# A decoder layer with a mixture of experts: weight pieces of 8 KB, four output buffers, an earlier x, and two output tiles run step by step together

## Chip, core and metric

The kernel runs on one core of one Trainium2 chip. The metric is the device time of one execution in microseconds (us). An execution has a span, from the first to the last instruction that the profiler saw, and a time, which is a little longer.

## What is computed

One layer of a decoder on 512 tokens of width 1024, all in float32. The part that the change touches is the end of the first sub-layer and all of the second:

```python
x = _layer_norm(ALPHA * x + gate1 * (y @ w_out[l]), ln1_g[l], ln1_b[l])
u = x * (1.0 + scale2) + shift2
# router: softmax over 16 experts, one group of 4 is chosen, then its top 2
h = jax.nn.silu(jnp.einsum('td,edf->tef', t, w_gate)) * jnp.einsum('td,edf->tef', t, w_up)
h = h * combine[..., None]
out = jnp.einsum('tef,efd->td', h, w_down)
x = _layer_norm(ALPHA * x + gate2 * f, ln2_g[l], ln2_b[l])
```

There are 16 experts, each with a gate and an up matrix of 1024 x 512 and a down matrix of 512 x 1024: 4 MB and 2 MB, 6 MB an expert, 96 MB in all. All 16 are read, whatever the routing.

## The kernel before

**Projections.** 42 column tiles of the input projection go through TensorE (PE), each weight split by ACT and DVE into a high and a low part. `uh` and `ul`, the two parts of the modulated input, are in the memory region `R_U`, the queries `q_sb` in `R_Q`, `yb` in `R_Y`. The last step makes y and its parts `yh` and `yl`; the semaphore `y_lo` counts its 8 pieces.

**Output projection.** `out_tile(t)` multiplies y by w_out for 128 tokens: 8 steps k of 6 matmuls (three products for each of two halves of 512 columns; lines 1411 to 1413). Each step k reads `woh[k]` and `wol[k]`, 8 KB per partition together, and each tile reads all of them. PE's order, written out by hand, is tile 0, tile 1, `to_router(0)`, tile 2, `logit_parts(0)`, `to_router(1)`, `logits(0)`, tile 3, and the rest of the router. After each tile DVE (lines 1053 to 1067) multiplies by gate1, adds `x1` (x again, 4 loads), takes the moments, normalises and writes `u2`, which ACT stores to DRAM and PE transposes (line 1381) for the router's logits. The first DVE operation (line 1053) waits for all four loads of `x1`, which SP issues once `y_lo` is 8, since `x1` lies over `q_sb`.

**Routing.** DVE ranks the logits and gives each expert a row of blocks of 32 tokens. The given inputs route 1, 2, 1, 1, 3, 2, 5, 3, 2, 1, 2, 2, 3, 5, 3 and 4 blocks to experts 0 to 15, 40 in all.

**Expert loop.** Block b: POOL gathers its tokens (128 rows of 1 KB of `u2_d`) into `xring`, PE transposes them, `gate_up(b)` makes 64 matmuls (line 1482), ACT the silu (line 786), DVE the product (1189), PE transposes h (1472), and `down(b)` makes 32 matmuls (1493) into `bank[3]`. In PE's order, `gate_up(b)` stands ahead of `down(b - 1)`. ACT copies the result into one of two buffers `ysb` (`y_out`, line 797) and stores it (line 799) to `y_d`: 128 rows of 1 KB, seen as 4 x 32 x 256. Ahead of the copy ACT waits until the store that last used the buffer has landed (`y_st`). ACT's order is `gated(b)`, `x_columns(b + 1)`, `y_out(b - 1)`, and `down(b)` waits until `y_out(b - 1)` has emptied the bank (`y_ev`).

**Weights of experts.** Three slots hold the experts' matrices; SP loads them (lines 387 and 392) in pieces of 1 MB: two halves of gate and up, two of down. Expert e + 3 goes into the slot of e: gate and up once the last `gate_up` of e is done (`gu_ps`), down once its last `down` is done (`d_ps`). A half of gate or up is four rows of 2 KB for each of 128 partitions, from rows 128 apart; a half of down two rows of 4 KB. Slot 0 (`R_U`, `R_Y`) is filled in two parts, half of gate and up after the projections, the rest behind the loads of `x1`; slot 1 (over w_out) when tile 3 is done; slot 2 when the logits are.

**Queues.** Transfers issued by SP run in the queue q1, those of ACT in q10, those of POOL in q0, all on the same 16 DMA engines. When the loop ends, POOL gathers each token's two results from `y_d` and ACT and DVE finish the layer.

Of the kernel before, what the change touches and what calls it, by code (L numbers as in the profile page):

```python
# [16 lines left out]
P = 128  # L17
# [89 lines left out]
def hybrid_layer(nc, x, c, ada_w, ada_b, w_in, attn_sink, rel_bias, conv_w, conv_b, lru_wa, lru_ba,  # L107
# [9 lines left out]
    y_d = dram("y_d", [(NBLK + 1) * SUB, D])  # L117

    ctx = ExitStack()
    with ctx:  # L120
# [138 lines left out]
        x1, _ = at(R_Q, "x1", [P, NT, D])  # L259
# [49 lines left out]
        assert R_Z + 48 * KB <= R_T + 16 * KB  # L309
# [10 lines left out]
        ysb = []  # L320
        for i in range(2):
            t_, o = at(o, f"ysb{i}", [P, 256])
            ysb.append(t_)
# [8 lines left out]
        fin = [[at(R_U + 12 * KB * i + 4 * KB * j, f"fin{i}{j}", [P, D])[0] for j in range(3)] for i in range(NT)]  # L332
# [9 lines left out]
        def sem(name):  # L342
# [18 lines left out]
        y_st = [sem(f"y_st{i}") for i in range(2)]  # L361
# [7 lines left out]
            mod2_raw mod2_row wout_ps ln_sqrt_in ln_sqrt x1_done u2_done u2T_ps u2T_sb part_ps part_sb logits_ps  # L369
# [26 lines left out]
        def _(sp):  # L396
# [61 lines left out]
            sp.dma_start(a2r[:, :], row_of(3)).then_inc(rows_in, 16)  # L458
            sp.dma_start(b2r[:, :], row_of(1)).then_inc(rows_in, 16)
# [12 lines left out]
            load_down(sp, 1, 1)  # L472

# [35 lines left out]
        def _(pool):  # L509
# [5 lines left out]
            for n in range(NA2):  # L515
                j, half = n // 2, n % 2
                if n == A2_BUFS:
# [10 lines left out]
                    pool.dma_start(rw[:, :, 0:NE], router_w.rearrange("(k p) e -> p k e", p=P)).then_inc(late_in, 16)  # L528
# [11 lines left out]
            pool.dma_start(y_d[(NBLK - 3) * SUB:(NBLK + 1) * SUB, :], zrow[:, :]).then_inc(S["y_zero"], 16)  # L540
            pool.wait_ge(S["y_zero"], 16 * 8)
# [28 lines left out]
            for q in y_st:  # L570
                pool.wait_ge(q, ((nblk + 1) // 2) * 16 + 16)
# [10 lines left out]
        def _(act):  # L582
# [23 lines left out]
            def split(t):  # L606
# [195 lines left out]
            gated(0)
            x_columns(1)
            gated(1)
            x_columns(2)
            y_out(0, 0, 16)
# [435 lines left out]
        def _(pe):  # L1242
# [172 lines left out]
            def out_tile(t):  # L1415
# [3 lines left out]
                if t >= 2:  # L1419
                    pe.wait_ge(S["fin_n"], t - 1)  # L1420
# [129 lines left out]
```

## Time and profile before

| | us |
|---|---|
| median of 3 runs | 803.24 (801.51 to 806.11) |
| the profiled execution, its time | 802.2 |
| its span | 800.0 |
| PE busy with matmuls in the span | 654.3 |
| first matmul of block 0 starts | 460.24 |
| the last store of y is issued | 758.25 |

The profile comes from one execution. A row of waits names the engine and line that waited, what it waited for, the total, how many times, and the longest. A timeline row has the start, the duration, the engine, the line, the operation and in brackets the idle time ahead of it with what ended it. DMA rows count packets; a packet is one contiguous piece, and those under 512 B are the 4-byte writes that signal the end of a transfer.

### The profile page before, as it was taken

How to read it: one execution, taken by the hardware profiler on the slowest of the kernel's cores; microseconds unless marked ns; L12 is line 12 of the kernel's file. 1: busy time of each engine (PE TensorE's matmuls, PEld its weight loads, DVE VectorE, ACT ScalarE, POOL GpSimd, SP SyncE). 2: the span in 40 equal slices, each digit the busy share in tenths (PEclk: the TensorE clock that was granted, in tenths of full speed). 3: DMA queues.
4: the chain of work that ended last, by engine and by line, in shares of the span. 5: the costliest groups of instructions: out<-in, count | busy, mean ns of one | idle time of the engine just before them, and what ended most of it. 6: DMA issues, size and time to landing. Idle time of an engine off the chain costs nothing.

```text
span 800.0 us, 15178 instructions
## 1 busy us (share of the span) xinstructions
PE 654.3 (82%) x5985; PEld 423.9 (53%) x5986; DVE 341.1 (43%) x657; ACT 251.0 (31%) x522; POOL 97.2 (12%) x184
## 2 busy tenths in 40 slices
PE   0799999999987999999895297979997769999800
PEld 0376666777755777777683144434553334555400
DVE  0355554587888776757545632000110000111148
ACT  0334433747454655545013011111111111111144
POOL 0221000200000000000000231211221111222230
PEclk9999999999989999999996589898998798999955
DMA  9999766461312232237918999999998999982162
GB/s 303 377 282 317 246 237 210 154 215 55 103 54 67 72 90 63 79 106 257 373 53 300 395 346 401 398 353 365 344 341 320 382 329 389 343 307 75 43 215 105
DMA packets 110033, 189.37 MB, mean 237 GB/s; under 512 B 4968, under 2 KB 57416, under 8 KB 106928
## 3 DMA queue, kind: packets, MB, share of 16 engines
q1 hardware_dynamic: 96288, 149.05, 53.4%
q0 software_dynamic: 7264, 31.87, 11.2%
q10 hardware_dynamic: 6448, 8.00, 2.8%
q8 instruction: 22, 0.36, 0.2%
q14 instruction: 11, 0.09, 0.0%
HBM read 175.23 MB, written 13.67 MB: 236 GB/s over the span
## 4 chain that ended last, share of the span: by engine, by line
PE 48%; DMA 18%; DVE 13%; SPq 11%; ACT 5%; issue 4%; POOL 0%; ACTq 0%; POOLq 0%; DVEq 0%
PE psum L1482 11%; DMA wu<-in_moe_w_up_dram 9%; SPq L387 7%; PE psum L1290 6%; DMA raw<-in_w_in_dram 6%; PE psum L1291 6%; PE psum L1292 6%; PE psum L1493 6%; SPq L392 2%; PE psum L1256 2%; SPq L401 1%; PE psum L1333 1%; DMA x<-in_x_dram 1%; PE psum L1465 1%; ACT ssb L729 1%
## 5 line engine op out<-in xcount | busy, mean ns | idle before, releaser
L1482 PE MATMUL psum<-wg,xs 128*32 128x256 f32 x1280 | 158.9, 402 | 27.2 <-DMA wu<-in_moe_w_up_dram 25.3
L1482 PE MATMUL psum<-wu,xs 128*32 128x256 f32 x1280 | 158.3, 402 | 0.0
L1290 PE MATMUL psum<-uh,whi 128*128 128x512 f32 x336 | 137.8, 410 | 1.6 <-DVE wlo L875 1.5
L1291 PE MATMUL psum<-ul,whi 128*128 128x512 f32 x336 | 131.2, 391 | 0.0
L1292 PE MATMUL psum<-uh,wlo 128*128 128x512 f32 x336 | 131.1, 390 | 0.0
L1482 PEld LDWEIGHTS psum<-wg,xs 128*32 128x32 f32 x1280 | 75.1, 114 | 86.3 <-DMA wu<-in_moe_w_up_dram 28.9
L1189 DVE TENSOR_TENSOR h_sb<-psum,hsil 64x256 f32<-64x256 f32 x40 | 17.1, 427 | 187.0 <-ACT hsil L786 187.0
L875 DVE TENSOR_TENSOR wlo<-raw,whi 128x1024 fp32r<-128x1024 f32 x42 | 51.4, 1224 | 69.1 <-ACT whi L613 68.9
L1493 PE MATMUL psum<-wd,hT 128*32 128x256 f32 x1280 | 78.6, 387 | 0.4 <-DVE hT L1193 0.4
L1290 PEld LDWEIGHTS psum<-uh,whi 128*128 128x128 f32 x336 | 63.4, 189 | 22.8 <-issue 7.4
L786 ACT ACTIVATE hsil<-psum 64x256 f32<-64x256 f32 x40 | 15.1, 376 | 187.0 <-PE psum L1482 187.0
L1482 PEld LDWEIGHTS psum<-wu,xs 128*32 128x32 f32 x1280 | 73.6, 114 | 0.0
L1291 PEld LDWEIGHTS psum<-ul,whi 128*128 128x128 f32 x336 | 63.4, 189 | 13.8 <-issue 1.9
L1292 PEld LDWEIGHTS psum<-uh,wlo 128*128 128x128 f32 x336 | 63.2, 188 | 13.6
L1493 PEld LDWEIGHTS psum<-wd,hT 128*32 128x32 f32 x1280 | 37.8, 111 | 29.4 <-issue 8.4
L613 ACT ACTIVATE whi<-raw 128x1024 fp32r<-128x1024 f32 x42 | 44.1, 1053 | 22.1 <-DMA raw<-in_w_in_dram 22.1
L548 POOL DMA_INDIRECT xring<-u_d,idn x44 | 43.7, 993 | 36.3 <-POOL idn L564 28.1
L1193 DVE COPY hT<-psum 128x128 f32<-128x128 f32 x40 | 11.7, 292 | 76.6 <-PE psum L1472 76.6
L563 POOL COPY xgs<-xring 128x256 f32<-128x256 f32 x42 | 16.9, 401 | 201.2 <-PE psum L1465 103.0
L552 POOL COPY idn<-idx 128x1 uint32<-128x1 uint32 x2 | 0.6, 321 | 296.7 <-DVE idx L1179 296.7
L729 ACT ACTIVATE ssb<-ssb,negm 128x256 f32<-128x256 f32 (+1 forms) x64 | 30.0, 469 | 20.7 <-DVE sm L973 20.6
L797 ACT ACTIVATE ysb<-psum 128x256 f32<-128x256 f32 x40 | 15.4, 384 | 63.4 <-PE psum L1493 63.4
(258 smaller groups left out, 833.1 us busy)
## 6 DMA issues: line engine op xcount, KB each, us to landing
wg<-in_moe_w_gate_dram SPq DMA_DIRECT2D x32, 1024.0 KB, 13.7
wu<-in_moe_w_up_dram SPq DMA_DIRECT2D x32, 1024.0 KB, 17.3
wd<-in_moe_w_down_dram SPq DMA_DIRECT2D x32, 1024.0 KB, 15.1
raw<-in_w_in_dram SPq DMA_DIRECT2D x42, 512.0 KB, 3.9
ada<-in_ada_w_dram POOLq DMA_DIRECT2D x16, 1024.0 KB, 6.8
ada<-in_ada_w_dram SPq DMA_DIRECT2D x8, 1024.0 KB, 17.4
y_d<-ysb ACTq DMA_DIRECT2D x40, 128.0 KB
y_d<-zrow POOLq DMA_DIRECT2D x8, 512.0 KB, 6.4
```

Of the source, the lines that this page charges most:

```text
L387: sp.dma_start(wgu[slot][m][:, ks, :], v[e][:, ks, :]).then_inc(gu_in[slot][half], 16)
L548: pool.indirect_dma_start(xring[par][:, :], None, u2_g, bass.IndirectOffsetOnAxis(ap=idn[par][:, 0:1], axis=0)).then_inc(gath[par], 16)
L563: pool.tensor_copy(xgs[:, :], xring[par][:, :]).then_inc(S["xgs_rdy"], 1)
L613: A(whi[t % 3][:, :, :], raw[t % 3][:, :].rearrange("p (k n) -> p k n", k=KT), ACT.Copy)\
L729: A(v, v, ACT.Exp, bias=negm[:, n % 4, 2 * a + b:2 * a + b + 1], accum_out=rsum[:, n % 4, 2 * a + b:2 * a + b + 1]).then_inc(S["exp_done"], 1)
L875: V.tensor_tensor(wlo[t % 3][:, :, :], r3, whi[t % 3][:, :, :].bitcast(F32), ALU.subtract)\
L1189: V.tensor_tensor(h_sb[64:128, :], psum[64:128, 0, 0:256], hsil[64:128, :], ALU.mult).then_inc(S["h_done_m"], 1)
L1290: mmul(bank[s % 2], h[:, k, :], uh[:, k, :], start=(k == 0), stop=False)
L1291: mmul(bank[s % 2], h[:, k, :], ul[:, k, :], start=False, stop=False)
L1292: ins = mmul(bank[s % 2], l[:, k, :], uh[:, k, :], start=False, stop=(k == KT - 1))
L1482: ins = mmul(psum[32 * g:32 * g + 32, 0, 0:256], xs[:, k % 2, k // 2, :], wgu[slot][g // 2][:, k, (g % 2) * 256:(g % 2) * 256 + 256], star ...
L1493: ins = mmul(psum[32 * g:32 * g + 32, 3, 0:256], hT[:, k % 2, k // 2, :], wdn[slot][:, k, g * 256:(g + 1) * 256], start=(k == 0), stop=(k ...
```

## The change

1. Gate and up are cut by `(p k)` in place of `(k p)`: partition p holds rows 8p to 8p + 7, so a half is one piece of 8 KB per partition. Down is cut so that its half is one piece of 8 KB too. To match, DVE writes `u2` with its columns permuted (8 elements, 512 bytes apart, for each p), `rw` is cut as the gate matrix is, and the transpose of h reads every second column.
2. Four buffers `ysb`, four semaphores `y_st`, ACT's loop unrolled by 4.
3. `x1` lies in `R_U`, free once the last projection is done, and is loaded then. The first half of expert 0's gate and up now waits for `y_lo` with the rest of expert 0.
4. Output tiles 2 and 3 run together: for each k up to 5 both tiles' six matmuls, with the router's work between steps; then steps 6 and 7 of tile 2, then those of tile 3. After each k the semaphore `wo_used` lets SP load one of six pieces of expert 1 over `woh[k]` and `wol[k]`.

```diff
-        x1, _ = at(R_Q, "x1", [P, NT, D])
+        x1, _ = at(R_U, "x1", [P, NT, D])
...
-        for i, o_ in enumerate((R_U, R_Z, R_B)):
-            wgu.append([at(o_ + 16 * KB * m, f"w{'gu'[m]}{i}", [P, KT, FF])[0] for m in range(2)])
-            wdn.append(at(o_ + 32 * KB, f"wd{i}", [P, FT, D])[0])
+        for i, homes in enumerate(((R_Q, R_U + 16 * KB, R_Y), (R_Z, R_Z + 16 * KB, R_T), (R_B, R_W, R_W + 16 * KB))):
+            wgu.append([at(homes[m], f"w{'gu'[m]}{i}", [P, KT, FF])[0] for m in range(2)])
+            wdn.append(at(homes[2], f"wd{i}", [P, FT, D])[0])
...
+        ysb = [at(R_W + 32 * KB + KB * i, f"ysb{i}", [P, 256])[0] for i in range(4)]
...
-        wg_v = moe_w_gate[0].rearrange("e (k p) f -> e p k f", p=P)
-        wu_v = moe_w_up[0].rearrange("e (k p) f -> e p k f", p=P)
-        wd_v = moe_w_down[0].rearrange("e (k p) n -> e p k n", p=P)
+        wg_v = moe_w_gate[0].rearrange("e (p k) f -> e p k f", p=P)
+        wu_v = moe_w_up[0].rearrange("e (p k) f -> e p k f", p=P)
+        wd_v = moe_w_down[0].rearrange("e (a p c) n -> e p a c n", p=P, c=2)
...
-            load_gate_up(sp, 0, 0, 0)
-            sp.wait_ge(S["y_lo"], KT)
             for t in range(NT):
                 sp.dma_start(x1[:, t, :], x[0, t * P:(t + 1) * P, :]).then_inc(x1_in, 16)
-
+                if t == 0:
+                    sp.dma_start(a2r[:, :], row_of(3)).then_inc(rows_in, 16)
+                    sp.dma_start(b2r[:, :], row_of(1)).then_inc(rows_in, 16)
+            sp.wait_ge(S["y_lo"], KT)
+            load_gate_up(sp, 0, 0, 0)
             load_gate_up(sp, 0, 0, 1)
             load_down(sp, 0, 0)
+            for n in range(6):
+                sp.wait_ge(S["wo_used"], n + 1)
+                ks = slice(4 * (n % 2), 4 * (n % 2) + 4)
+                if n < 4:
+                    sp.dma_start(wgu[1][n // 2][:, ks, :], (wg_v, wu_v)[n // 2][1][:, ks, :]).then_inc(gu_in[1][n % 2], 16)
+                else:
+                    load_down_half(sp, 1, 1, n - 4)
             sp.wait_ge(S["wout_ps"], 2 * NT)
...
-            load_gate_up(sp, 1, 1, 0)
-            load_gate_up(sp, 1, 1, 1)
-            load_down(sp, 1, 1)
...
-            with act.Fori(2, nblk, 2) as b:
-                gated(b)
-                x_columns(b + 1)
-                y_out(b - 1, 1, b * 8)
-                gated(b + 1)
-                x_columns(b + 2)
-                y_out(b, 0, b * 8 + 16)
...
+            with act.Fori(4, nblk, 4) as b:
+                for j in range(4):
+                    gated(b + j)
+                    x_columns(b + (j + 1))
+                    if j == 0:
+                        y_out(b - 1, 3, b * 4)
+                    else:
+                        y_out(b + (j - 1), j - 1, b * 4 + 16)
...
-                V.scalar_tensor_tensor(u2[t % 2][:, :], zt[:, :], rstd[:, t:t + 1], b2r[:, :], ALU.mult, ALU.add)\
-                    .then_inc(S["u2_done"], 1)
+                V.scalar_tensor_tensor(u2[t % 2][:, :].rearrange("t (k p) -> t p k", k=KT), by_k(zt), rstd[:, t:t + 1],
+                                       by_k(b2r), ALU.mult, ALU.add).then_inc(S["u2_done"], 1)
...
-            out_tile(2)
-            logit_parts(0)
-            to_router(1)
-            logits(0)
-            out_tile(3)
-            logit_parts(1)
+            pe.wait_ge(S["fin_n"], 2)
+            for k in range(6):
+                for t in (2, 3):
+                    for n in range(2):
+                        ins = out_product(t, n, k)
+                ins.then_inc(S["wo_used"], 1)
+                if k == 1:
+                    logit_parts(0)
+                if k == 3:
+                    to_router(1)
+                    logits(0)
+                if k == 5:
+                    logit_parts(1)
+            for t in (2, 3):
+                for k in (6, 7):
+                    for n in range(2):
+                        ins = out_product(t, n, k)
+                ins.then_inc(S["wout_ps"], 2)
+            logits(1)
             to_router(2)
-            logits(1)
```

How the change moves PE's work is seen in its order of instructions. Before, behind tile 1 (woh_125 to woh_139 are w_out's eight steps, a matmul into psum; u_0 and u_1 are the two buffers `u2`), tile 2 runs through all steps, then the router's work stands, then tile 3 begins:

```order
L1381 MATMUL psum<-cst,u_0_145 128x128 [waits u2_done]
...
L1411 MATMUL psum<-woh_125,yh 128x512 [waits fin_n]
...
L1394 MATMUL psum<-u2T_147,rw_sb 32x128 [waits u2T_sb,late_in]
...
L1381 MATMUL psum<-cst,u_1_146 128x128 [waits u2T_sb,u2_done]
...
L1402 MATMUL psum<-rbr_sb,ones 128x16 [waits part_sb]
L1403 MATMUL psum<-cst,lgT 128x16
L1411 MATMUL psum<-woh_125,yh 128x512 [waits fin_n]
```

After the change the same place reads so:

```order
L1389 MATMUL psum<-cst,u_0_145 128x128 [waits u2_done]
...
L1419 MATMUL psum<-woh_125,yh 128x512 [waits fin_n]
...
L1419 MATMUL psum<-woh_127,yh 128x512
...
L1402 MATMUL psum<-u2T_147,rw_sb 32x128 [waits u2T_sb,late_in]
...
L1419 MATMUL psum<-woh_129,yh 128x512
...
L1389 MATMUL psum<-cst,u_1_146 128x128 [waits u2T_sb,u2_done]
...
L1410 MATMUL psum<-rbr_sb,ones 128x16 [waits part_sb]
L1411 MATMUL psum<-cst,lgT 128x16
```

There is one wait for DVE's first operation (`fin_n`) in place of two, each step's matmuls stand twice (for tiles 2 and 3), and the logits' matmuls stand between steps.

SP's queue before, from the last projection's rows to the first refill (row_142 and row_143 are the factors `a2r` and `b2r`, x_150 is `x1`, and wg_186, wu_187 and wd_188 slot 0, the next three numbers slot 1):

```order
L458 DMA row_142<-mod_d 128x1024 [waits proj_ps]
...
L387 DMA wg_186<-in_moe_w_gate_dram 128x4x512
L387 DMA wu_187<-in_moe_w_up_dram 128x4x512
L463 DMA x_150<-in_x_dram 128x1024 [waits y_lo]
...
L392 DMA wd_188<-in_moe_w_down_dram 128x2x1024 x2
L468 DMA iota<-in_consts_dram 128x192 [waits wout_ps]
L469 DMA gate2r<-mod_d 128x1024
L387 DMA wg_189<-in_moe_w_gate_dram 128x4x512
```

And after:

```order
L459 DMA x_150<-in_x_dram 128x1024 [waits proj_ps]
L461 DMA row_142<-mod_d 128x1024
L462 DMA row_143<-mod_d 128x1024
L459 DMA x_150<-in_x_dram 128x1024 x3
L385 DMA wg_186<-in_moe_w_gate_dram 128x2048 [waits y_lo]
...
L388 DMA wd_188<-in_moe_w_down_dram 128x2048 x2
L471 DMA wg_189<-in_moe_w_gate_dram 128x2048 [waits wo_used] x2
L471 DMA wu_190<-in_moe_w_up_dram 128x2048 [waits wo_used] x2
L388 DMA wd_191<-in_moe_w_down_dram 128x2048 [waits wo_used] x2
L475 DMA iota<-in_consts_dram 128x192 [waits wout_ps]
```

The loads of x moved ahead of the wait for `y_lo` and all of expert 0 behind it, expert 1 moved from behind tile 3 to between its steps, and each piece is a run of 2048 elements where it was 4 of 512 or 2 of 1024.

## Rows read from the trace of the kernel before

**Rows 1.** The page: span, busy times, DMA busy in tenths by slices of 20 us
```profile
span 800.0 us, 15178 instructions
...
PE 654.3 (82%) x5985; PEld 423.9 (53%) x5986; DVE 341.1 (43%) x657; ACT 251.0 (31%) x522; POOL 97.2 (12%) x184
...
DMA  9999766461312232237918999999998999982162
```

**Rows 2.** Stretches: busy us of engines (x instructions), granted clock, DMA share, GB/s
```profile
370.10:392.20 22.10, 22.04 (x96) 17.91 (x96) 9.73 (x12) 5.25 (x6) 0.00 (x0) 1.00 1.00 376
...
410.50:422.10 11.60, 11.60 (x56) 9.40 (x60) 5.12 (x7) 0.95 (x3) 0.00 (x0) 1.00 0.11 45
466.00:542.00 76.00, 61.29 (x943) 32.56 (x940) 14.91 (x26) 11.08 (x29) 14.93 (x30) 0.94 1.00 374
```

**Rows 3.** Waits of the whole run: us in total, times, longest us
```profile
PEld psum L1482 <- DMA wu<-in_moe_w_up_dram: 28.9, 8, 5.8
...
PE psum L1482 <- DMA wu<-in_moe_w_up_dram: 25.3, 8, 5.3
...
DVE row L1053 <- DMA x<-in_x_dram: 11.4, 1, 11.4
```

**Rows 4.** Chain that ended last, start us and us: two stretches of the expert loop
```profile
483.81 17.66 DMA wu<-in_moe_w_up_dram
...
743.04 3.59 PE psum L1482 x64
...
749.13 2.92 PE psum L1482 x49
```

**Rows 5.** DMA packets: 21 to 26, 450 to 456, 439 to 443 us
```profile
DMA packets 289, 2.11 MB, mean 421 GB/s; under 512 B 32, under 2 KB 32, under 8 KB 32
...
DMA packets 1164, 2.32 MB, mean 386 GB/s; under 512 B 33, under 2 KB 33, under 8 KB 1164
...
DMA packets 423, 1.64 MB, mean 410 GB/s; under 512 B 18, under 2 KB 18, under 8 KB 423
```

**Rows 6.** DMA queues 11 to 15 us: packets, MB, share of 16 engines
```profile
q1 hardware_dynamic: 165, 1.21, 87.8%
q10 hardware_dynamic: 165, 0.15, 13.5%
```

**Rows 7.** Queue q10 (stores): 567 to 569, 563 to 565, 739.4 to 740.4 us
```profile
q10 hardware_dynamic: 66, 0.07, 9.5%
...
q10 hardware_dynamic: 37, 0.04, 5.3%
...
q10 hardware_dynamic: 93, 0.09, 26.3%
```

**Rows 8.** Timeline of ACT, stores of y: the 15th, the 28th, the last
```profile
580.38 0.56 ACTq L799 DMA_DIRECT2D y_d<-ysb  x1
...
687.77 0.55 ACTq L799 DMA_DIRECT2D y_d<-ysb  x1
...
758.25 0.55 ACTq L799 DMA_DIRECT2D y_d<-ysb  x1
```

**Rows 9.** Timeline of SP: first refill of expert 3 and of expert 9
```profile
466.42 0.40 SPq L387 DMA_DIRECT2D wg<-in_moe_w_gate_dram  x1
...
573.79 0.38 SPq L387 DMA_DIRECT2D wg<-in_moe_w_gate_dram  x1
```

**Rows 10.** Timeline of PE: transposes of tiles 0 and 3, first expert block
```profile
395.30 1.09 PE L1381 MATMUL psum<-cst,u 128*128 128x128 f32 x8 [3.16 <-DVE u L1067]
...
429.10 1.97 PE L1381 MATMUL psum<-cst,u 128*128 128x128 f32 x8 [4.16 <-DVE u L1067]
...
460.24 0.64 PE L1482 MATMUL psum<-wg,xs 128*32 128x256 f32 x2 [0.47 <-ACT xs L790]
```

**Rows 11.** Timeline of DVE, first and last operation after output tile 0
```profile
388.36 1.23 DVE L1053 TENSOR_TENSOR row<-psum,row 128x1024 f32<-128x1024 f32 x1 [11.39 <-DMA x<-in_x_dram]
...
393.96 1.29 DVE L1067 SCALAR_TENSOR_TENSOR u<-row,rstd,row 128x1024 f32<-128x1024 f32 x1
```

More of the change, by code:

```diff
@@ L305, in hybrid_layer @@
         wgu, wdn = [], []
[L306 to L309 removed]
+        for i, homes in enumerate(((R_Q, R_U + 16 * KB, R_Y), (R_Z, R_Z + 16 * KB, R_T), (R_B, R_W, R_W + 16 * KB))):
+            wgu.append([at(homes[m], f"w{'gu'[m]}{i}", [P, KT, FF])[0] for m in range(2)])
+            wdn.append(at(homes[2], f"wd{i}", [P, FT, D])[0])
+        assert R_Z + 32 * KB == R_T and R_B + 16 * KB == R_W
         o = R_T + 16 * KB
@@ L319, in hybrid_layer @@
         hT, o = at(o, "hT", [P, 2, 2, SUB])
[L320 to L323, printed above, removed]
+        ysb = [at(R_W + 32 * KB + KB * i, f"ysb{i}", [P, 256])[0] for i in range(4)]
         gate2r, o = at(o, "gate2r", [P, D])
@@ L331, in hybrid_layer @@
         fsum = small("fsum", [P, NT, 3])
-        fin = [[at(R_U + 12 * KB * i + 4 * KB * j, f"fin{i}{j}", [P, D])[0] for j in range(3)] for i in range(NT)]
+        fin = [[at(home + 4 * KB * i, f"fin{i}{j}", [P, D])[0] for j, home in enumerate((R_Q, R_U + 16 * KB, R_Y))]
+               for i in range(NT)]
         psum = ctx.enter_context(nc.psum_tensor("psum", [P, 8, 512], F32))
@@ L360, in hybrid_layer @@
         u2_st = [sem(f"u2_st{i}") for i in range(2)]
-        y_st = [sem(f"y_st{i}") for i in range(2)]
+        y_st = [sem(f"y_st{i}") for i in range(4)]
         out_st = sem("out_st")
@@ L539, in _ @@
                 pool.dma_start(y_d[(NE + 4 * n) * SUB:(NE + 4 * n) * SUB + P, :], zrow[:, :]).then_inc(S["y_zero"], 16)
-            pool.dma_start(y_d[(NBLK - 3) * SUB:(NBLK + 1) * SUB, :], zrow[:, :]).then_inc(S["y_zero"], 16)
-            pool.wait_ge(S["y_zero"], 16 * 8)
+            for b, n in ((NBLK - 3, 4), (NBLK + 1, 3)):
+                pool.dma_start(y_d[b * SUB:(b + n) * SUB, :], zrow[0:n * SUB, :]).then_inc(S["y_zero"], 16)
+            pool.wait_ge(S["y_zero"], 16 * 9)
             for q in u2_st:
@@ L791, in x_columns, with y_out @@
                     .then_inc(S["xs_rdy"], 1)
-            def y_out(b, par, stored):
+            def y_out(b, q, stored):
                 act.wait_ge(S["d_ps"], b + 1)
-                act.wait_ge(y_st[par], stored)
-                A(ysb[par][:, :], bank[3][:, 0:256], ACT.Copy).then_inc(S["y_ev"], 1)
+                act.wait_ge(y_st[q], stored)
+                A(ysb[q][:, :], bank[3][:, 0:256], ACT.Copy).then_inc(S["y_ev"], 1)
                 act.wait_ge(S["y_ev"], b + 2)
-                act.dma_start(y_v[:, bass.ds(b * SUB, SUB), :], ysb[par][:, :]).then_inc(y_st[par], 16)
+                act.dma_start(y_v[:, bass.ds(b * SUB, SUB), :], ysb[q][:, :]).then_inc(y_st[q], 16)
             x_columns(0)
[L802 to L806, printed above, removed]
+            for b in range(4):
+                gated(b)
+                x_columns(b + 1)
+                if b >= 1:
+                    y_out(b - 1, b - 1, 16)
             act.wait_ge(S["ctrl_done"], 1)
             nblk = act.value_load(ctrl[0:1, NUM:NUM + 1], min_val=NE, max_val=NBLK)
-            with act.Fori(2, nblk, 2) as b:
-                gated(b)
-                x_columns(b + 1)
-                y_out(b - 1, 1, b * 8)
-                gated(b + 1)
-                x_columns(b + 2)
-                y_out(b, 0, b * 8 + 16)
-            pairs = (nblk + 1) // 2
-            y_out(pairs * 2 - 1, 1, pairs * 16)
+            with act.Fori(4, nblk, 4) as b:
[6 more added lines that the diff above has]
+                        y_out(b + (j - 1), j - 1, b * 4 + 16)
+            quads = (nblk + 3) // 4
+            y_out(quads * 4 - 1, 3, quads * 16)
             def weigh(t):
@@ L1042, in _, with by_k @@
                         .then_inc(S["y_lo"], 1)
+            def by_k(row):
+                return row[:, :].rearrange("t (p k) -> t p k", k=KT)
             dve.wait_ge(rows_in, 16 * 3)
@@ L1471, in h_transpose @@
                 for c in range(2):
-                    ins = nc.tensor.transpose(bank[2][:, c * 64:(c + 1) * 64], h_sb[64:128, c * P:(c + 1) * P],
+                    ins = nc.tensor.transpose(bank[2][:, c * 64:(c + 1) * 64], h_sb[64:128, bass.ds(c, P, 2)],
                                               ident[64:128, 64:128])
@@ L1526, in _ @@
             for done in ("gu_ps", "xT_m_ps", "d_ps"):
-                pe.sem_inc(S[done], 1)
+                pe.sem_inc(S[done], 3)
 _INS = ["x", "c", "ada_w", "ada_b", "w_in", "attn_sink", "rel_bias", "conv_w", "conv_b", "lru_wa", "lru_ba",
```

19 lines of the change are left out of this document (8 added, 11 removed).

## The prediction

> **What bounds the kernel now.** I read the page first [rows 1]: PE is busy 82% of the 800.0 us, but the DMA engines are full from about 430 to 700 us as well. So I cut the span into stretches. In the output projection PE is never idle inside a tile (96 matmuls in 22.1 us, 0.23 us each), while DMA is nearly idle beside tile 3 (45 GB/s) [rows 2]. In the first part of the expert loop, 466 to 542 us, DMA is at 1.00 and PE has idle time. The waits say for what: PE's longest are for the experts' weights, 25.3 us as matmuls see it and 28.9 as weight loads see it (the same 8 waits), and DVE waited once, 11.4 us, for x [rows 3]. The chain shows such a wait (17.66 us on `wu`) and, late in the loop, the pace that PE keeps without one: a block every 749.13 - 743.04 = 6.09 us [rows 4]. The loop takes 758.25 - 460.24 = 298 us [rows 8, 10] where 40 x 6.09 = 244; of the 54 us between, 27 are those waits, and the rest is what surrounds them (PE resumes at 1.2 GHz, it passes from expert to expert). So the loop is bound by PE and DMA by turns: its price is the times at which weights land, and what else is on the DMA engines.
>
> **What each piece costs on a DMA engine.** With 16 engines busy, 257 pieces of 8 KB pass in 5 us, 1131 of 2 KB in 6, 405 of 4 KB in 4 [rows 5]: per engine 0.311, 0.085 and 0.158 us each. An expert is 128 pieces of 2 KB and 32 of 4 KB per engine, 15.9 us, and becomes 48 of 8 KB, 14.9 us. That is the gain: 1.0 us an expert.
>
> The stores of y share those engines, but not all 16. A lone store moves 93 packets of 1 KB in 1 us at 26.3% of 16 engines [rows 7] (its last row): four engines, 0.045 us a packet, so 32 packets or 1.44 us on each of the four. These four set the landing of all weights: 3 experts and the gate and up of a fourth (58.6 us), 9 stores (13) and about 3 us of gathers make 75 of the 76 us from 466 to 542 [rows 2].
>
> How queues take turns is the point on which I stand. Beside 2 KB pieces a store gets 66 packets through in 2 us on its four engines, 0.121 us each (0.085 + 0.045 = 0.130); beside 4 KB pieces 37, 0.216 us each (0.158 + 0.045 = 0.203) [rows 7]. So one store packet passes for one weight piece, whatever its size, and a store takes 3.9 or 6.9 us. For 8 KB pieces the same is seen at the start, where SP's loads of 8 KB meet ACT's small ones: 165 packets each in 4 us, 0.388 us a pair [rows 6]. With 8 KB weights a packet costs 0.311 + 0.045 = 0.356 us and a store 32 x 0.356 = **11.4 us**, against a new block each 6.09. Before, the worst (6.9) was just above 6.09 and two buffers never made ACT wait.
>
> The Trainium skill (DMA: Bandwidth & Descriptors, Queues, rings and completion order) states that an engine drains a whole packet of typically 9 to 17 descriptors from one queue before it switches. By that rule a store would need 2 to 4 turns, an estimate of 7 to 23 us. The trace shows turns of one piece, and the sum goes by it.
>
> **The change part by part.**
>
> *x and tile 0.* x is issued at about 369.4 in place of 377.0 (388.36 - 11.39 [rows 11]). With the three factor rows it is 3.5 MB, 9.8 us at 376 GB/s [rows 2], so it lands at 379, ahead of the end of tile 0 (370.1 + 48 x 0.23 = 381.1). DVE's step takes 393.96 + 1.29 - 388.36 = 6.9 us [rows 11]: `u2` of tile 0 is ready at 388.0 in place of 395.25, and PE loses its 3.16 us wait [rows 10]. PE ends tile 1 at 392.2 in both.
>
> *Tiles 2 and 3 together.* From 395.30 to 422.1 PE did the first transposes, both tiles and the router's pieces between: 26.8 us. Now it starts at 392.2; it does one more `logit_parts` (0.7), and saves about 1.5 since it has not idled before: it ends at 418.2. Tile 2 is complete only 12 matmuls (2.8 us) earlier, at 415.4. DVE then has both tiles' steps in a row: 415.4 + 2 x 6.9 = 429.2. Before, the last one was done at 429.1 [rows 10]. What x gains, the pairing takes back: +0.2 us. `logits(1)` now waits on ACT behind its store of tile 2's `u2` (422.4), and `to_router(2)` behind it, but both end by 427, ahead of 429.2. From there nothing in the router's path changes: first block at about 460.4.
>
> *The permuted write of `u2`* has no row. The nearest, the plain write, is 1.29 us for 1024 elements [rows 11]; I take that, and at most twice it, which on two steps in a row is +2.6 us. The Trainium skill (SBUF — State Buffer, Door 1: the DMA port swizzle) states a penalty for each access that leaves a 16-byte line, which this write does at every element; no row here shows its price.
>
> *Expert 1 early.* Its six pieces now load from 396 to about 418, and the queue is free by 455 in place of 465. It gains almost nothing: with three slots, the next load (expert 3) waits for the end of block 0's `gate_up`, 466.42 [rows 9], not for DMA. The first block's gather may land up to 1 us sooner. Expert 0, wholly behind `y_lo`, lands at about 394: hidden.
>
> *The loop*, on the four engines. Stretch 1, from 466.4: experts 3 to 8 are each asked for before the one ahead has landed. Their 89.4 us, 4 us of gathers and N stores of 1.44 us give the end T = 559.8 + 1.44 N; stores drain from about 475, N = (T - 475)/11.4; so N = 8.5, T = 572. With four buffers ACT has then issued 12.5 stores. Before, it had issued 13.5 (the 15th at 580.38 [rows 8]): **6 us late**. Waits for weights that this stretch had are replaced by waits for buffers. The slots are full then, the four stores left drain in 6 us, and expert 9's load comes with the 15th `gate_up`: 573.79 before [rows 9], now 579.
>
> Stretch 2, experts 9 to 15: T = 579 + 104.3 + 4 + 1.44 N and N = (T - 581)/11.4, so N = 10.7 and T = 703; 13 + 10.7 + 4 = 27.7 stores are issued by then. Without gaps the 28th leaves at 704. In a gap of 1 us (expert 10 waits for the 18th `gate_up`) 0.7 of a store passes for 1.44 us each, which brings the 28th to about 701. Before it left at 687.77 [rows 8]: **+13 us**. From there both kernels run at 6.09 us a block, the stores drain at once, and the finish is untouched.
>
> *The rest.* A transpose of h from every second column, a ninth zeroing store (in the projections), the unrolled ACT loop: 2 small weight loads a block, under other work, nothing; if each cost 0.1 us, 4 us.
>
> **Sum.** 802.2 (the profiled execution; 1.0 below the median) + 0.2 + 13 = 815.4; on the median 816. I give 815.
>
> **Rivals.** *A, faster:* an engine gives stores a turn for every 4 KB of a large piece, or stores get several packets in a row. Then a store takes 6.9 us or less, as now, buffers suffice, and 1.0 us an expert is won where PE waits for weights, experts 3 to 6 and 9 to 12: 8 us, 795. The page's rule on whole packets, at its low end, leads here. For it: the pieces of 8 KB have no store beside them in this trace, only loads. Against: 165 to 165 [rows 6]. Chance 0.22.
> *B, no change:* the turns are as I say, but DMA has gaps in stretch 2. Three us of them pass 2 stores; N becomes 13, 30 stores are issued by 709, and the lag of the 28th shrinks to about 1 us: 804. The sum is as sensitive as that. Chance 0.14.
> *C, much slower:* a pair costs 0.388 as in rows 6, a store 12.4 us: T and N go as above to a lag of about 20, with the permuted write 23: 826. Chance 0.14.
> *Forecast:* 0.50, its own range 808 to 821.
>
> **Numbers.** 0.5%, or 4 us, is about what a measurement of this kernel can tell from no change. Slower: forecast, C and a little of B, 0.66; same: most of B, 0.11; faster: A and a remainder, 0.23. The range reaches from just below A to between C's two ends: 793 to 827.
>
> **What would show it.** On the loop's ACT rows, waits of `ysb` for a DMA, from the 10th block on and again past the 20th, of 4 to 6 us each, with PE's `down` matmuls idle behind them, and blocks 11.4 us apart; waits for weights down from 27 us to under 10. q10's packets beside 8 KB pieces at 11 per us on four engines. `u2` of tile 0 near 388, of tile 3 near 429, first block near 460.5. If q10 runs at 18 packets per us or more, A holds and I am wrong; if stores run as slowly as said, but ACT never waits, it was the time over which weights flow.

## The result and the profile after

The changed kernel takes 818.97 us (median of 4 runs, 813.09 to 819.99) against 803.91 us before: 1.018 times as long, 95% interval 1.014 to 1.023: slower, but whether by more or less than 2% is open. The profiled execution took 818.95 us with a span of 816.8, which is 16.8 more than before [rows 1].

I read the views in the order of the prediction. The page first (busy us, share of the span, instructions; DMA in tenths by slices of 20.4 us):

```profile
span 816.8 us, 15148 instructions
...
PE 665.8 (82%) x5985; PEld 432.3 (53%) x5986; DVE 344.0 (42%) x657; ACT 250.7 (31%) x522; POOL 97.8 (12%) x185
...
DMA  9999765553212222238965699998789997511152
```

PE has the same matmuls and is busy 11.5 us longer, 8.0 of it in the expert loop (259.94 us before, 267.95 after; both rows stand under e1). Some matmuls behind a pause run at the lower clock, as in this stretch from 552 to 560 us (bounds, us, busy us and instructions of PE, PEld, DVE, ACT, POOL; granted clock, DMA share, GB/s):

```profile
552.00:556.00 4.00, 0.58 (x6) 0.50 (x10) 0.50 (x2) 0.76 (x2) 0.00 (x0) 0.66 1.01 415
556.00:560.00 4.00, 4.00 (x40) 1.79 (x39) 0.22 (x1) 0.38 (x1) 0.00 (x0) 0.50 1.02 426
```

PE is busy 0.58 of the first 4 us, and in the next 4 it runs at a granted clock of 0.50, the lower level. The waits of the whole run (total, times, longest):

```profile
ACT hsil L790 <- issue: 63.7, 10, 7.8
...
ACT ysb L801 <- DMA y_d<-ysb: 47.7, 14, 6.4
...
DVE row L1061 <- DMA x<-in_x_dram: 6.5, 1, 6.5
```

The 25.3 us in which PE waited for `wu` [rows 3] are gone from the list. In their place ACT waits for stores of y. The first row is new too: ten times ACT came late to the silu of a block through its own earlier instruction, the issue of a store, and not through PE. The chain through the loop, where before `wu` stood [rows 4]:

```profile
523.13 35.47 DMA y_d<-ysb
559.23 5.11 ACTq L803
566.08 5.28 PE psum L1500 x64
...
650.54 42.72 DMA y_d<-ysb
693.90 5.03 ACTq L803
700.72 4.94 PE psum L1500 x64
```

The stores in this chain take 35 to 43 us from issue to landing, since up to three others lie ahead of them in the queue. The packets from 640 to 644 us, where only pieces of 8 KB and stores are on the engines, as rows 7 had it for smaller pieces:

```profile
DMA packets 272, 1.69 MB, mean 422 GB/s; under 512 B 22, under 2 KB 72, under 8 KB 72
...
q1 hardware_dynamic: 220, 1.64, 97.7%
q10 hardware_dynamic: 52, 0.05, 3.6%
```

22 of these packets are the small writes that end a transfer. It leaves 272 - 72 = 200 weight pieces, 12.5 on each of 16 engines, and 72 - 22 = 50 store packets, 12.5 on each of four: one store packet for one weight piece. An equal count over 4 us would also come out if each queue sent ten pieces in a row. A window of 0.35 us, 641.2 to 641.55 us, tells the two apart:

```profile
DMA packets 21, 0.14 MB, mean 410 GB/s; under 512 B 0, under 2 KB 4, under 8 KB 4
```

Four store packets for four engines, and four again in each of the next three such windows (to 642.6 us). So the queues take turns piece by piece, and a turn here takes 0.35 us.

ACT's row shows the pace and the new stall (start, duration, then the wait ahead of it):

```profile
548.08 0.38 ACT L801 ACTIVATE ysb<-psum 128x256 f32<-128x256 f32 x1 [3.64 <-DMA y_d<-ysb]
548.63 5.76 ACTq L803 DMA_DIRECT2D y_d<-ysb  x1
...
588.81 0.56 ACTq L803 DMA_DIRECT2D y_d<-ysb  x1
...
640.30 6.58 ACTq L803 DMA_DIRECT2D y_d<-ysb  x1
...
650.54 6.87 ACTq L803 DMA_DIRECT2D y_d<-ysb  x1
...
704.95 0.56 ACTq L803 DMA_DIRECT2D y_d<-ysb  x1
...
774.19 0.56 ACTq L803 DMA_DIRECT2D y_d<-ysb  x1
```

From the copy at 548.08 to the next one waited for (558.68) it is 10.6 us, and so on while the weights flow. The rows at 588.81, 704.95 and 774.19 answer to the 15th, the 28th and the last store of [rows 8]: 8.4, 17.2 and 15.9 us later. The front answers to [rows 10, 11]:

```profile
372.15 0.47 PE L1419 MATMUL psum<-woh,yh 128*128 128x512 f32 x1 [0.78 <-ACT gt L671]
...
464.54 0.64 PE L1500 MATMUL psum<-wg,xs 128*32 128x256 f32 x2 [0.47 <-ACT xs L794]
```
```profile
385.48 1.23 DVE L1061 TENSOR_TENSOR row<-psum,row 128x1024 f32<-128x1024 f32 x1 [6.46 <-DMA x<-in_x_dram]
...
391.08 2.08 DVE L1075 SCALAR_TENSOR_TENSOR u<-row,rstd,row 128x1024 f32<-128x1024 f32 x1
...
418.25 1.23 DVE L1061 TENSOR_TENSOR row<-psum,row 128x1024 f32<-128x1024 f32 x1 [16.34 <-PE psum L1421]
...
431.51 1.96 DVE L1075 SCALAR_TENSOR_TENSOR u<-row,rstd,row 128x1024 f32<-128x1024 f32 x1
```

So the 16.8 us split into four. The first out product is 2.05 us late (372.15 against 370.10). From there to block 0 the kernel takes 92.39 us where it took 90.13: 2.3 more. From block 0 to the last store it takes 774.19 - 464.54 = 309.65 where it took 298.01: 11.6 more. The last 0.9 is behind the loop.

### The profile page after: what moved, and what is told of

The parts are those of the page before. It is cut to its first block, busy times and chain, and to the rows that moved or that the text cites. A ratio compares the mean times of both kernels' runs of the same rounds, so it can differ in the third digit from the quotient of the medians.

```text
span 816.8 us, 15148 instructions
## 1 busy us (share of the span) xinstructions
PE 665.8 (82%) x5985; PEld 432.3 (53%) x5986; DVE 344.0 (42%) x657; ACT 250.7 (31%) x522; POOL 97.8 (12%) x185
## 4 chain that ended last, share of the span: by engine, by line
PE 52%; DMA 22%; DVE 12%; ACT 6%; issue 4%; SPq 2%; ACTq 1%; POOL 0%; POOLq 0%; DVEq 0%
DMA y_d<-ysb 14%; PE psum L1500 12%; DMA raw<-in_w_in_dram 6%; PE psum L1298 6%; PE psum L1511 6%; PE psum L1300 6%; PE psum L1299 6%; PE psum L1419 2%; PE psum L1421 2%; PE psum L1420 2%; PE psum L1264 2%; ACTq L803 1%; SPq L401 1%; PE psum L1490 1%; PE psum L1341 1%
## 5 line engine op out<-in xcount | busy, mean ns | idle before, releaser
L1500 PE MATMUL psum<-wg,xs 128*32 128x256 f32 x1280 | 164.5, 414 | 2.3 <-issue 1.9
L1500 PE MATMUL psum<-wu,xs 128*32 128x256 f32 x1280 | 163.9, 414 | 0.0
L1500 PEld LDWEIGHTS psum<-wg,xs 128*32 128x32 f32 x1280 | 77.4, 119 | 65.9 <-issue 21.2
L1500 PEld LDWEIGHTS psum<-wu,xs 128*32 128x32 f32 x1280 | 76.8, 119 | 0.0
L1490 PE MATMUL psum<-cst,h_sb 64*128 64x64 f32 x80 | 17.5, 300 | 37.6 <-DVE h_sb L1197 30.1
L801 ACT ACTIVATE ysb<-psum 128x256 f32<-128x256 f32 x40 | 15.3, 383 | 88.4 <-DMA y_d<-ysb 47.7
L567 POOL COPY xgs<-xring 128x256 f32<-128x256 f32 x42 | 16.8, 399 | 213.8 <-PE psum L1483 115.2
L1490 PEld LDWEIGHTS psum<-cst,h_sb 64*128 64x128 f32 x80 | 12.4, 203 | 54.7 <-issue 54.7
L1201 DVE COPY hT<-psum 128x128 f32<-128x128 f32 x40 | 11.7, 292 | 65.3 <-PE psum L1490 63.5
```

Source lines behind the costliest of these rows:

```text
L567: pool.tensor_copy(xgs[:, :], xring[par][:, :]).then_inc(S["xgs_rdy"], 1)
L1490: ins = nc.tensor.transpose(bank[2][:, c * 64:(c + 1) * 64], h_sb[64:128, bass.ds(c, P, 2)], ident[64:128, 64:128])
L1500: ins = mmul(psum[32 * g:32 * g + 32, 0, 0:256], xs[:, k % 2, k // 2, :], wgu[slot][g // 2][:, k, (g % 2) * 256:(g % 2) * 256 + 256], star ...
```

## The experiments

Each kernel is a change to the kernel after or before, as its diff says. "Front" is the stretch from the first out product to block 0's first matmul, "loop" the one from there to the issue of the last store (with four issues a store, the last of them), both from the profiled execution. Ratios are to the kernel before on the same chip, with 95% intervals. e1 and e8 write the rows of `y_d` in another order than the last gathers read them: their output is not the layer's, the amount of work is the same.

| kernel | us | ratio | first out product | front | loop |
|---|---|---|---|---|---|
| before | 803 | 1 | 370.1 | 90.1 | 298.0 |
| after | 819.0 | 1.018 (1.014 to 1.023) | 372.2 | 92.4 | 309.7 |
| e1, contiguous stores | 772.3 | 0.962 (0.960 to 0.964) | 371.4 | 92.6 | 264.9 |
| e2, before + 8 KB pieces | 826.8 | 1.029 (1.027 to 1.031) | 370.3 | 93.1 | 320.5 |
| e3, after with old pieces | 802.5 | 1.001 (0.998 to 1.003) | 370.5 | 91.0 | 297.6 |
| e5, gate and up in 4 KB | 800.2 | 0.996 (0.994 to 0.998) | 372.6 | 91.8 | 292.7 |
| e6, four issues a store | 774.3 | 0.966 (0.961 to 0.970) | 371.4 | 92.8 | 268.0 |
| e7, eight buffers | 815.0 | 1.016 (1.009 to 1.023) | 374.3 | 92.1 | 306.1 |
| e8, before + contiguous stores | 779.7 | 0.973 (0.969 to 0.977) | 368.4 | 91.2 | 276.6 |
| e9, e6 + tiles 2, 3 apart | 768.8 | 0.958 (0.954 to 0.963) | 372.6 | 85.8 | 268.4 |
| e10, e9 with 4 KB, plain write | 771.1 | 0.961 (0.958 to 0.964) | 371.8 | 85.2 | 271.3 |
| e11, e9 again | 768.1 | 0.957 (0.954 to 0.959) | 372.3 | 86.0 | 268.5 |
| e12, e9 + late zeroing | 766.3 | 0.955 (0.953 to 0.957) | 370.1 | 85.9 | 267.9 |

**e1: the store on 16 engines.**

```diff
-        y_v = y_d.rearrange("r (g n) -> g r n", g=4)
+        y_v = y_d.rearrange("r (g n) -> (r g) n", g=4)
...
-                act.dma_start(y_v[:, bass.ds(b * SUB, SUB), :], ysb[q][:, :]).then_inc(y_st[q], 16)
+                act.dma_start(y_v[bass.ds(b * P, P), :], ysb[q][:, :]).then_inc(y_st[q], 16)
```

> The changed kernel, but each store of y is written as one contiguous run of 128 rows of 1 KB, so that its packets lie on all 16 engines and not on four (the rows of y_d then stand in another order than the last gathers read them; the amount of work is the same, the output is not the layer's). Theory (a store gets one packet in per 8 KB weight piece on only four engines): a store is 8 packets an engine, 8 x 0.356 = 2.8 us, below the 6.09 us of a block; ACT's waits for stores of y (68 us) fall to nothing, the loop falls from 310 us to 275 to 290, the time from 819 to 785 to 800. Rival 1 (the 8 KB loads are slow by themselves, wherever the stores go): waits for wg or wu appear, time 812 or more. Rival 2 (the loss is in the front, and in the unrolled ACT loop): time 805 or more.

It measured 772.3, 13 us below the low end of the theory's own range. The loop as one stretch, of the kernel before, of the changed kernel, and of this one:

```profile
460.24:758.25 298.01, 259.94 (x4000) 136.97 (x4000) 36.48 (x86) 45.82 (x120) 62.17 (x124) 0.93 0.87 317
```
```profile
464.54:774.19 309.65, 267.95 (x4000) 143.51 (x4000) 36.48 (x86) 45.65 (x120) 61.94 (x124) 0.93 0.74 299
```
```profile
464.01:728.88 264.87, 252.53 (x4000) 138.62 (x4000) 36.48 (x86) 45.67 (x120) 61.95 (x124) 0.99 0.86 349
```

And one store on ACT's row, beside 8 KB pieces again:

```profile
643.85 0.34 ACTq L803 DMA_DIRECT2D y_d<-ysb  x1
```

The same 4000 matmuls cost 15.4 us less than in the changed kernel: PE hardly pauses, and the mean granted clock is 0.99. No wait of ACT or PE for a store or for weights is left in the loop, and an issue takes 0.34 us. Both rivals (812 or more, 805 or more) are out. That the gain is larger than the theory had it fits these 15.4 us, which the expectation did not count; it named only ACT's waits. That the stores on four engines were also what made most weights late in the kernel before is seen in e8.

**e2, e3: the pieces alone, and all but the pieces.** e2 is the kernel before with

```diff
-        wg_v = moe_w_gate[0].rearrange("e (k p) f -> e p k f", p=P)
+        wg_v = moe_w_gate[0].rearrange("e (p k) f -> e p k f", p=P)
```

and its like for up, down, the router's weights, `u2` and the transpose of h. e3 is the changed kernel with these lines turned back.

> The kernel before with the 8 KB pieces alone (u2, the router's weights and the transpose of h permuted to match); two buffers of y, x late, output tiles one after the other. Theory: a store takes 10.7 to 11.4 us as in the changed kernel, and with two buffers in place of four ACT is held up two stores earlier in both stretches: 5 us a store less of cover, twice two stores, so some 10 to 20 us more than the changed loop's loss of 12: 825 to 835. Rival (four stores in flight at once are what fills the queue and does the harm): 804 to 815.

> The changed kernel with the pieces of before (2 KB and 4 KB, u2 written plainly): four buffers, x early, tiles 2 and 3 together, expert 1 early stay. Theory: the loop is again 298 us or a little less (the stores' buffers never fill), the front stays 2 to 3 us late: 803 to 806. Rival (four buffers, the unrolled ACT loop or the early loads cost in the loop): 810 or more.

e2 came out inside the theory's range (826.8), e3 half a us below it (802.5). e2's row of waits, and e3's:

```profile
ACT ysb L796 <- DMA y_d<-ysb: 144.8, 20, 8.8
```
```profile
PE psum L1500 <- DMA wu<-in_moe_w_up_dram: 23.7, 7, 5.2
```

The pieces alone bring the waits for stores, and with two buffers they cost 22 us in the loop. Without them PE waits for `wu` as before, and four buffers, x early, the pairing and expert 1's early load together are worth nothing (ratio 1.001). In e2, which has at most two stores under way, no issue took more than 1.1 us. The front has a part of its own: e2's is 3.0 us longer than before (93.1 against 90.1), with x late and the tiles apart, so the pieces alone, with the permuted write of `u2`, lengthen it.

**e5: pieces of 4 KB.**

```diff
-        wg_v = moe_w_gate[0].rearrange("e (p k) f -> e p k f", p=P)
+        wg_v = moe_w_gate[0].rearrange("e (p a h c) f -> e p h a c f", p=P, h=2, c=2)
...
-                for k in range(KT):
+                for i, k in enumerate((0, 1, 4, 5, 2, 3, 6, 7)):
```

> The changed kernel with the same assignment of rows to partitions, but each half of gate and up as two pieces of 4 KB a partition (rows 0, 1, 4, 5 and 2, 3, 6, 7 of the partition's eight; the matmuls take them in that order); down stays at 8 KB. Theory (one turn per piece, whatever its size): a store packet then waits for 0.158 us or 0.311 us, on the mean of 64 pieces of 4 KB and 16 of 8 KB 0.189, so a store takes 32 x 0.234 = 7.5 us, a little over the block's 6.09: ACT waits for stores 5 to 15 us in all in place of 68, time 800 to 808. Rival (the permuted order of rows or of u2 is what costs): 815 or more. Rival (an engine gives a turn after so many bytes, not after each piece): store cadence stays 10.7 us and the time 817 to 820.

It measured 800.2, within the theory's range, though no wait for a store is left at all. Gate and up are now in pieces of 4 KB, down still in pieces of 8 KB, and the store's packets pass at two paces. From 558 to 559 us there are only pieces of 4 KB beside them; from 561 to 563 us those of down pass too:

```profile
DMA packets 116, 0.41 MB, mean 406 GB/s; under 512 B 2, under 2 KB 22, under 8 KB 116
```
```profile
DMA packets 206, 0.84 MB, mean 420 GB/s; under 512 B 7, under 2 KB 31, under 8 KB 182
```

The first has 22 - 2 = 20 store packets in 1 us on four engines, 0.20 us each, as 0.158 + 0.045 had it. The second has 31 - 7 = 24 in 2 us, 0.33 us each, beside 206 - 182 = 24 pieces of 8 KB: again one for one. The some 150 pieces of 4 KB beside them are about what the other 12 engines pass in 2 us at 0.158 us each (152, an estimate). So the turn is one piece, whatever its size, and the third possibility, a turn after so many bytes, is out.

**e6: the same places, 16 engines, the layer's own output.**

```diff
-                act.dma_start(y_v[:, bass.ds(b * SUB, SUB), :], ysb[q][:, :]).then_inc(y_st[q], 16)
+                for g in range(4):
+                    act.dma_start(y_v[g, bass.ds(b * SUB, SUB), :], ysb[q][g * SUB:(g + 1) * SUB, :]).then_inc(y_st[q], 16)
```

> The changed kernel, whose store of y is cut into four transfers of 32 rows, one for each group of 256 columns, into the same places; the output is again the layer's. Each then has 32 rows as its outer dimension and should lie on 16 engines (2 packets on each). Theory: landings as in the run with contiguous stores (7 us), the loop near 265 us. ACT issues four transfers in place of one, 4 x 0.35 to 0.55 us, so at most 1.7 us more a block, and has 3.8 us of waiting ahead of each silu to hide it in: 771 to 777. Rival (the issues delay the silu): 40 x 1 us or more, 800 to 830. Rival (a cut store stays on four engines): 815 or more.

774.3, as the theory had it. Four issues take 1.75 us together (ACT's row), and ACT still waits for PE ahead of each silu (the waits):

```profile
560.11 1.75 ACTq L804 DMA_DIRECT2D y_d<-ysb  x4
```
```profile
ACT hsil L790 <- PE psum L1501: 150.1, 40, 7.8
```

**e7: eight buffers.**

```diff
-        y_st = [sem(f"y_st{i}") for i in range(4)]
+        y_st = [sem(f"y_st{i}") for i in range(8)]
...
-            with act.Fori(4, nblk, 4) as b:
+            with act.Fori(8, nblk, 8) as b:
```

> The changed kernel with eight buffers of y in place of four (eight semaphores, ACT's loop unrolled by eight). Theory: with three stores under way ACT's issue instruction itself stood for 3.5 to 7.6 us, so the queue holds no more than three or four stores of 128 packets; buffers beyond four give nothing, the blocks stay 10.7 us apart and the issue takes over the whole wait: 815 to 820. Rival (as the sum in the prediction has it: each buffer lets ACT run one store ahead in each of two stretches): four more stores of cover, time 800 to 810.

Its ratio, 1.016, can't be told from the 1.018 of four buffers, and 800 to 810 is ruled out; the loop of the profiled execution is 3.5 us shorter, and the start of the output projection 2.1 us later. The wait for a buffer is gone; the issue has taken it over, and the silu stands behind it (ACT's row, and the waits):

```profile
557.97 9.78 ACTq L804 DMA_DIRECT2D y_d<-ysb  x1
```
```profile
ACT hsil L791 <- issue: 92.0, 11, 10.3
```

**e8: the kernel before with contiguous stores.** The diff of e1 on the kernel before.

> The kernel before, with each store of y written as one contiguous run of 128 rows of 1 KB (output not the layer's, the same amount of work), all else as before: 2 KB and 4 KB pieces, two buffers. Theory (weights land when the four engines with the stores have done their share): spreading takes 1.44 - 0.36 = 1.08 us a block off these four engines; the waits for weights (25 us on PE) mostly go, and the loop falls from 298 us to 265 to 275: 768 to 780. If so the 8 KB pieces are worth less than 5 us once the stores are spread. Rival (the pieces of 8 KB are what made the run with contiguous stores fast): 785 to 800.

779.7: this one edit wins 2.7% where the whole change lost 1.8%. But I expected the 8 KB pieces to be worth less than 5 us once stores are spread, and the loop says 276.6 against e1's 264.9. PE still waits for weights, 9.0 us where it was 25.3, with the DMA engines busy 0.91 of the stretch:

```profile
459.64:736.21 276.57, 254.00 (x4000) 136.64 (x4000) 36.50 (x86) 45.83 (x120) 62.18 (x124) 0.97 0.91 343
```
```profile
PE psum L1482 <- DMA wu<-in_moe_w_up_dram: 9.0, 4, 4.0
```

The 11.7 us between them are about the 1.0 us an expert of the prediction, for 12 experts. But e1 also has four buffers and expert 1 early, and no run takes these apart, so that the pieces are the cause is not shown.

**e9: tiles 2 and 3 apart, on e6.**

```diff
-            for k in range(6):
-                for t in (2, 3):
...
+            out_tile(2)
+            logit_parts(0)
+            to_router(1)
+            logits(0)
+            out_tile(3)
...
+                    if t == 3 and k < 6:
+                        ins.then_inc(S["wo_used"], 1)
```

> The kernel with the four issues per store, and output tiles 2 and 3 one after the other as in the kernel before (x early stays, expert 1's pieces load behind the steps of tile 3). Theory (what x gains, the pairing takes back): the last output step on DVE starts 3 to 4 us earlier against the first out product, as DVE then has one step behind tile 3 and not two: 3 to 4 us faster than the run with four issues, 767 to 774. Rival (x early gains nothing in the front): as with four issues, within 1 us.

768.8. The front is 7.0 us shorter than e6's, more than the 3 to 4 expected. DVE's last write of `u2` in e9, and ahead of it the first out product on PE:

```profile
372.63 0.47 PE L1420 MATMUL psum<-woh,yh 128*128 128x512 f32 x1 [0.78 <-ACT gt L671]
```
```profile
419.74 1.23 DVE L1062 TENSOR_TENSOR row<-psum,row 128x1024 f32<-128x1024 f32 x1 [5.56 <-PE psum L1422]
...
425.34 1.96 DVE L1076 SCALAR_TENSOR_TENSOR u<-row,rstd,row 128x1024 f32<-128x1024 f32 x1
```

It ends at 427.30, 54.7 us from the first out product; in the changed kernel it was 433.47 - 372.15 = 61.3, before 58.9. Against the changed kernel the pairing alone is turned back, so the pairing costs 6.6. Against the kernel before, x early and the slower write together gain 4.3 us; what x gains by itself no run isolates. My expectation had counted only what x gains against the kernel before.

**e10 and e11: no permuted write, and e9 again beside it.**

```diff
-        wg_v = moe_w_gate[0].rearrange("e (p k) f -> e p k f", p=P)
+        wg_v = moe_w_gate[0].rearrange("e (a p c) f -> e p a c f", p=P, c=2)
...
-                    ins = nc.tensor.transpose(bank[1][:, c * P:(c + 1) * P], xgs[:, c * P:(c + 1) * P], ident)
+                    ins = nc.tensor.transpose(bank[1][:, c * P:(c + 1) * P], xgs[:, bass.ds(c, P, 2)], ident)
```

> The kernel with four issues per store and tiles 2 and 3 apart, with gate and up cut so that u2 needs no permuted write: partition p holds rows 256 a + 2 p + c (a 0 to 3, c 0 and 1), pieces of 4 KB, two a half; u2 is written plainly, the router's weights are cut as in the kernel before, and the transpose of the gathered rows reads every second column. Down stays at 8 KB. Sum: the plain write saves 1.96 - 1.29 = 0.7 us behind tile 3; the pieces cost 64 x 0.158 + 16 x 0.311 = 15.1 us an expert and engine in place of 14.9, times 12, so 2 us: 1 to 2 us slower than the 8 KB pieces run beside it, a ratio of 1.000 to 1.003. Rival (the permuted write costs more than its row shows, through who waits for it): 2 us or more faster than the 8 KB pieces.

> The same kernel as the run with four issues per store and tiles 2 and 3 apart, again, for the pair with the run of 4 KB pieces on one chip: 768 to 770, ratio to the kernel before 0.954 to 0.962.

771.1 and 768.1, 3.0 us where 1 to 2 were expected; the intervals just overlap (0.958 to 0.964, 0.954 to 0.959). Front and loop go the way the sum said, 0.8 us less and 2.8 us more, where it had 0.7 and 2. The 8 KB pieces are worth their permuted write by little.

**e12: the ninth zeroing store later.** All kernels that derive from the changed one start the output projection late. In the timelines of PE they lose it at one place: from the 17th projection (168.1 us in the kernel before) to the 19th (186.4) the changed kernel takes 1.8 us longer than before, and e7, which has ten such stores, 2.7 us. The eight of before are issued from 150.5 to 154.3 us, just ahead.

```diff
-            for b, n in ((NBLK - 3, 4), (NBLK + 1, 3)):
-                pool.dma_start(y_d[b * SUB:(b + n) * SUB, :], zrow[0:n * SUB, :]).then_inc(S["y_zero"], 16)
-            pool.wait_ge(S["y_zero"], 16 * 9)
+            pool.dma_start(y_d[(NBLK - 3) * SUB:(NBLK + 1) * SUB, :], zrow[:, :]).then_inc(S["y_zero"], 16)
+            pool.wait_ge(S["y_zero"], 16 * 8)
+            pool.wait_ge(S["proj_ps"], 30)
+            pool.dma_start(y_d[(NBLK + 1) * SUB:(NBLK + 4) * SUB, :], zrow[0:3 * SUB, :]).then_inc(S["y_zero"], 16)
+            pool.wait_ge(S["y_zero"], 16 * 9)
```

> The kernel with four issues per store and tiles 2 and 3 apart; the ninth store that zeroes y_d (0.4 MB, which the changed kernel needs for its larger y_d) is moved from behind the other eight, at 154 us, to behind the 30th projection. Theory: the 2 us by which the projections of all nine kernels that derive from the changed one end late arise between their 17th and 19th projection, where PE waits for DVE on an attention bias behind these stores; without the ninth there the 19th projection starts 1 to 2 us earlier against the first, the first out product is at 369 to 371 us, and the time is 1 to 2 us below the run of the same kernel with the store in its place (768.1): 766 to 767.5. Rival (the shift is from something else, or the store costs the same wherever it is): 768 to 769.

766.3, the lowest median of all, though its interval (0.953 to 0.957) overlaps that of e11 (0.954 to 0.959), so the gain in time is not clear of noise. The stretch from the 17th to the 19th projection is: 18.2 us in e12 and 18.2 to 18.3 in the three kernels with eight such stores, 19.7 to 20.2 in the eight kernels with nine, 21.05 in e7. The first out product is at 370.1. PE's first idle time behind the 17th projection, in the changed kernel and in e12:

```profile
176.76 1.09 PE L1353 MATMUL psum<-cst,ssb 128*128 128x128 f32 x8 [2.38 <-DVE ssb L959]
```
```profile
174.64 1.09 PE L1356 MATMUL psum<-cst,ssb 128*128 128x128 f32 x8 [0.65 <-DVE ssb L962]
```

How the store makes DVE late is not shown; that it costs 1.8 us, and where, is.

## Why the prediction came out right

The forecast was 815 (808 to 821, range 793 to 827), the result 819.0. Point by point:

- **One store packet per weight piece.** Right, beside pieces of 8 KB and of 4 KB, with 12.5 on each engine in 4 us of the changed kernel, and piece by piece (4 in 0.35 us). I had 0.356 us for a pair and 11.4 us a store; a turn takes 0.35 us, and while the weights flow ACT's copies follow each other 10.2 to 11.0 us apart. Rival A (795: turns of 4 KB, or several packets in a row) is out: it needed 18 packets per us on the four engines, and 12.5 passed. The rule on whole packets of 9 to 17 descriptors in the Trainium skill (DMA: Bandwidth & Descriptors, Queues, rings and completion order) is not borne out by the short windows, where no queue gets 9 pieces in a row. The pace of the stores alone would not tell: 10.7 us lies within the 7 to 23 us that I had estimated by that rule.
- **165 to 165 [rows 6].** My best witness for pieces of 8 KB was weaker than I took it for. The line above these rows in that view reads 330 packets, 80 of them under 512 B and 182 under 8 KB. So there were 330 - 182 = 148 pieces of 8 KB against at most 182 - 80 = 102 packets of q10 with data. That the counts came out equal was chance, and 0.388 us was not the time of a pair; rival C (826), which stood on it, is out with a turn of 0.35 us. The rule was right all the same, and rows 7 carried it.
- **Waits for buffers take the place of waits for weights.** Right: 47.7 us of waits on ACT against the 25.3 on PE that went. What I missed is the stall of the issue: with three or more stores under way beside weights, eleven issues on ACT took 3.5 to 7.6 us and held the silu. It changes no pace, since both wait for the same packets, but it voids the part of the reasoning that counted buffers: e7's eight gave nothing clear of noise.
- **6 us late at the 15th store, 13 at the 28th.** From block 0 on, which itself is 4.3 us late, the 15th is 4.1 us late and the 28th 12.9. The loop's sum (+13) measured 11.6. Rival B (no change: gaps in the weights' stream let stores pass) and rival C (a pair of 0.388 us, a lag of 20) are out by this term.
- **+0.2 us in the front.** Wrong in size: +2.3, and the first out product 2.05 late on top. The write of `u2` took 2.08 and 1.96 us where I took 1.29 and had twice that as the bound; on two steps in a row this is 1.4. The rest is tile 2, complete 46.1 us from the first out product and not 45.3. The ninth zeroing store, which I costed at nothing, was 1.8 us (e12); the rest of the 2.05 is within what kernels with the same projections differ by (368.4 to 370.3 in the kernel before, e2 and e8). The 16-byte rule of the Trainium skill (SBUF — State Buffer, Door 1: the DMA port swizzle) pointed the right way: the permuted write took 0.7 to 0.8 us more for 1024 elements, though no run shows that the lines are the reason.
- **x at 379.** Wrong: issued at 371.41 and not 369.4, not landed until 385.5, 14 us and not 9.8. PE did not wait for it, since it is busy with tile 1 until 394, so it cost nothing. `u2` of tile 0 was there at 393.2 (388 said), of tile 3 at 433.5 (429), block 0 began at 464.5 (460.5).
- **Expert 1 early gains nothing.** Not tested by itself; e3 has it with all the rest of the change at a ratio of 1.001.

So the sum was 815.4 = 802.2 + 0.2 + 13; with the measured terms it is 800.0 + 2.05 + 2.3 + 11.6 + 0.9, or 816.8 of span. The mechanism of the loop was right, the front was not, and that two errors of size (loop 1.4 too much; front and first out product together 4.1 too little) partly cancelled was luck.

## What to carry to other kernels

Count a small transfer's packets per engine, not in all: 32 on four engines waited for 32 turns, 8 on 16 engines for 8, and that one line was worth 45 us of loop here (42 with the layer's own output, e6). The Trainium skill states the cause in DMA: Bandwidth & Descriptors, Rules for kernel authors: an outermost dimension below 16 confines a transfer to at most that many engines; e1 and e6 agree, with 309.7 to 264.9 and 268.0 us of loop. Larger pieces on a busy queue make each turn longer for every other queue (0.12, 0.20 and 0.35 us beside 2, 4 and 8 KB), so spread the small transfers first and enlarge the pieces after: with the stores on four engines the 8 KB pieces cost 22 us of loop (e2), with them spread, 8 KB in place of 4 KB for gate and up gained 2.8 (e10, e11).

And when two tiles are run step by step together, ask what follows the last of them: here DVE then had two steps of 7 us in a row, and x's gain went into that (6.6 us, e9).

## What the runs showed beyond that

- With three or more stores of 128 packets under way in q10 beside weights, most issues on ACT took long: eleven took 3.5 to 7.6 us with four buffers and eleven 4.6 to 9.8 with eight; with two buffers none took more than 1.1. Further buffers then move the wait from a semaphore into the instruction, where it also blocks what stands behind.
- A store on 16 engines is not only faster to land (about 7 us beside 8 KB pieces, against 35 to 43 in the chain's stores); its issue takes 0.34 us in place of 0.55.
- PE's 4000 matmuls of the loop cost 252.5 us at a mean granted clock of 0.99 and 268.0 at 0.93. Of the 44.8 us between these loops 15.4 are not waiting, but matmuls that take longer.
- A write of 1024 fp32 elements on DVE with 512 bytes between neighbours took 1.96 to 2.08 us against 1.29.
- One more store of 0.4 MB of zeroes at 155 us held up the projections by 1.8 us.
